# A streaming encoder layer on eight cores: another order of its first transfers, the first up-projection weights loaded during the mixer, and the down-projection weights loaded once

## The edit

Four things change. **SyncE's first transfers** come in another order: four x tiles and the gain of the first norm, then the constants and a small piece of `bc` (g_v, with a semaphore of its own), then tile 4; tile 5 waits for the third block of w_in, tile 6 for the fourth, and the rest of `bc` and tiles 7 and 8 follow. **w_o** is issued by GpSimd behind its block 0, not behind w_in. **w_up 0 to 2** of the first half are issued behind GpSimd's block 4, those of the second half at the end of the first half's products; for this `gp2` and `junk2` move into `bc`, and gp2 is loaded once, after the last `dve_mn`. **w_down** is loaded in the first half only.

```diff
--- before.py
+++ after.py
@@ -144,9 +144,9 @@
     accl = [cb.take([128, 480], F32) for _ in range(NSET)]
     gT = cb.take([128, 24, GCOLS], BF16)
     ident = cb.take([128, 128], F32)
-    cc_ = Carve(wup0)
-    gp2 = cc_.take([128, D], F32)
-    junk2 = [cc_.take([128, D], BF16) for _ in range(2)]
+
+    gp2 = bc[:, 0:D]
+    junk2 = [bc[:, 1024 + 512 * i:1536 + 512 * i].bitcast(BF16) for i in range(2)]
     cc2 = Carve(acc0)
     t2 = [cc2.take([128, D], F32) for _ in range(2)]
 
...
@@ -271,13 +271,21 @@
         sp.dma_start(out=y_d[t, :, :], in_=x1[:, t % 9, :]).then_inc(m_y[t % 9], 16)
 
     def sp_program():
-        for t in range(9):
+        for t in range(4):
             sp_load(t)
             if t == 0:
                 sp.dma_start(out=bc[:, 0:1024], in_=bc_d[:, 0:1024]).then_inc(m_gpre, 16)
-                sp.dma_start(out=cst[:], in_=cst_d[:, :]).then_inc(m_cst, 16)
-            if t == 3:
-                sp.dma_start(out=bc[:, 1024:KBS], in_=bc_d[:, 1024:KBS]).then_inc(m_bc, 16)
+        sp.dma_start(out=cst[:], in_=cst_d[:, :]).then_inc(m_cst, 16)
+        sp.dma_start(out=bc[:, BC_GV:BC_GV + 512], in_=bc_d[:, BC_GV:BC_GV + 512]).then_inc(m_gv, 16)
+
+        sp_load(4)
+        sp.wait_ge(m_win[2], 16)
+        sp_load(5)
+        sp.wait_ge(m_win[3], 16)
+        sp_load(6)
+        sp.dma_start(out=bc[:, BC_GP1:KBS], in_=bc_d[:, BC_GP1:KBS]).then_inc(m_bc, 16)
+        sp_load(7)
+        sp_load(8)
         for t in range(17):
             sp_store(t)
             if t + 9 < 17:
@@ -292,10 +300,11 @@
         for t in range(8):
             sp_reload(t)
         sp.dma_start(out=ident[:, :], in_=ident_d[:, :]).then_inc(m_id, 16)
+        sp.wait_ge(v_mn, 17)
+        sp.dma_start(out=gp2[:, :], in_=bc_d[:, BC_GP2:BC_GP2 + D]).then_inc(m_gp2, 16)
         for h in range(2):
-            sp.wait_ge(p_up, 144 * (h + 1))
-            sp.dma_start(out=gp2[:, :], in_=bc_d[:, BC_GP2:BC_GP2 + D]).then_inc(m_gp2, 16)
             if h == 0:
+                sp.wait_ge(p_up, 144)
                 sp.wait_ge(v_halo, 1)
                 sp.wait_ge(m_h2, 16 * 9)
                 sp.dma_start(out=hn2T[:, :, 2:HCOLS], in_=h2_d[:, :, :]).then_inc(m_h2l, 16)
@@ -338,6 +347,8 @@
                     ct, o = hh // 2, (hh % 2) * 64
                     pool.dma_start(out=wr_bd[o:o + 64, ct, o:o + 64], in_=wr_d[hh]).then_inc(m_wri, 16)
                     pool.dma_start(out=wi_bd[o:o + 64, ct, o:o + 64], in_=wi_d[hh]).then_inc(m_wri, 16)
+
+    def pool_wo():
         for k2 in range(2):
             pool.dma_start(out=wo_sb[:, 4 * k2:4 * k2 + 4, :], in_=wo_d[:, 4 * k2:4 * k2 + 4, :]).then_inc(m_wo[k2], 16)
 
@@ -345,7 +356,7 @@
 
         t = tiles_of(k)[s]
         if t == 0:
-            pool.wait_ge(m_bc, 16)
+            pool.wait_ge(m_gv, 16)
         pool.wait_ge(a_vn, t + 1)
         if k > 0:
             pool.wait_ge(p_s, 4 * k)
@@ -426,16 +437,26 @@
     def pool_a():
         for k in range(7):
             pool_block(k)
+            if k == 0:
+                pool_wo()
+            if k == 4:
+                pool_wup_first()
     def pool_wup(h, j):
-        if j >= 3:
+        if h * 24 + j >= 3:
             pool.wait_ge(p_up, 2 * ((h * 24 + j - 3) * 3 + 3))
         pool.dma_start(out=wup[j % 3][:, :, :].rearrange("p a b -> p (a b)"), in_=wup_d[j, :, :]).then_inc(m_wup[j % 3], 16)
 
+    def pool_wup_first():
+
+        pool.wait_ge(p_v, 17)
+        pool.wait_ge(p_u, 20)
+        pool.wait_ge(p_g, 20)
+        for j in range(3):
+            pool_wup(0, j)
+
     def pool_b(h):
         if h == 0:
 
-            pool.wait_ge(p_u, 20)
-            pool.wait_ge(p_g, 20)
             pool.wait_ge(p_wo, 17)
             pool.wait_ge(p_tr, 34)
             pool.wait_ge(v_mn, 17)
@@ -444,12 +465,10 @@
         else:
             pool.wait_ge(v_t2, 8)
             pool.wait_ge(p_dn, 8)
-        pool_wup(h, 0)
-        pool_wup(h, 1)
         for j in range(24):
-            if j + 2 < 24:
+            if 0 < j < 22:
                 pool_wup(h, j + 2)
-            if j < 12:
+            if h == 0 and j < 12:
                 pool.dma_start(out=wdn_sb[:, 2 * j:2 * j + 2, :], in_=wdn_d[:, 2 * j:2 * j + 2, :]).then_inc(m_wdn[j], 16)
             for p, (t0, n) in enumerate(PIECES):
                 u = (h * 24 + j) * 3 + p
@@ -462,6 +481,9 @@
                     sl = al[:, n + 2:n + 134].rearrange("p (a b) -> p a b", a=2)[:, :, 0:64]
                     pool.tensor_tensor(out=gT[:, j, NPH:NPH + NSS].rearrange("p (a b) -> p a b", a=2), in0=sg, in1=sl,
                                        op=ALU.mult).then_inc(l_gs, 1)
+        if h == 0:
+            for j in range(3):
+                pool_wup(1, j)
 
     def pool_c(h):
         for t in TILES[h]:
@@ -751,8 +773,8 @@
                 pe.wait_ge(v_t2, t - 1)
             for nh in range(2):
                 for c in range(24):
-                    if t == TILES[h][0] and nh == 0 and c % 2 == 0:
-                        pe.wait_ge(m_wdn[c // 2], 16 * (h + 1))
+                    if t == 0 and nh == 0 and c % 2 == 0:
+                        pe.wait_ge(m_wdn[c // 2], 16)
                     m = pe.matmul(B[4 + 2 * (t % 2) + nh][:, :], lhsT=gT[:, c, c0:c0 + 128],
                                   rhs=wdn_sb[:, c, nh * 512:(nh + 1) * 512], start=(c == 0), stop=(c == 23))
             m.then_inc(p_dn, 1)
@@ -1206,6 +1228,8 @@
         dve.wait_ge(a_rm, t + 1)
         if t > 0:
             dve.wait_ge(l_x1, t)
+        if t == 0:
+            dve.wait_ge(m_bc, 16)
         dve.scalar_tensor_tensor(out=mixn[:, :], in0=WO[:, :], scalar=SM(k, "rm", s), in1=bc[:, BC_GP1:BC_GP1 + D], op0=ALU.mult,
                                  op1=ALU.mult).then_inc(v_mn, 1)
 
@@ -1303,7 +1327,6 @@
         dve_hn1(3)
         dve_setup2()
         dve_cs()
-        dve.wait_ge(m_bc, 16)
         for k in range(7):
             dve_block(k)
     def dve_b(h):
@@ -1337,7 +1360,7 @@
         dve.wait_ge(l_g, 72 * (h + 1))
         if h == 1:
             dve.wait_ge(l_gs, 24)
-        dve.wait_ge(m_gp2, 16 * (h + 1))
+        dve.wait_ge(m_gp2, 16)
         for t in TILES[h]:
             dve.wait_ge(a_rf, t + 1)
             if t - TILES[h][0] >= 2:
```

## What the kernel has to compute

```python
def layer(x, ...):
    hn = rmsnorm(x, g_pre1)
    z = hn @ w_in                       # 1024 -> 2048: gate_a, xa, u, v
    xa_c, new_conv = causal_dwconv(xa, conv_prev, w_conv_a, b_conv_a)
    h, h_last = rg_lru(xa_c, ...)       # recurrence along time
    ya = rmsnorm(h * gelu(gate_a), g_out_a)
    vn = layernorm(v, g_v, b_v)
    yb = rmsnorm(spatial_gate(u, vn, w_s, b_s), g_out_b)
    mix = concat([ya, yb]) @ w_o
    x = x + rmsnorm(mix, g_post1)
    hn2 = rmsnorm(x, g_pre2)
    up = hn2 @ w_up                     # 1024 -> 6144
    upc, new_ffn = causal_dwconv(up, ffn_prev, w_conv_f, b_conv_f)
    f = (gelu(upc[..., :D_FF]) * upc[..., D_FF:]) @ w_down   # 3072 -> 1024
    x = x + rmsnorm(f, g_post2)
```

## Where the time went without the edit

| | |
|---|---|
| median of 3 runs | 1056.79 us (1054.6 to 1058.49) |
| the profiled execution, its own time | 1051.79 us |
| its span on the slowest core (core 3) | 1050.7 us |
| spans of all eight cores | 1039.1 to 1050.7 us |
| granted TensorE clock, mean of a core | 0.915 to 0.925 of full |
| TensorE busy with matmuls | 838.9 us, 80% |
| VectorE, ScalarE, GpSimd busy | 60%, 48%, 36% |

### One profiled run, no edit

How to read it: one execution, slowest core, us unless ns; L and a number is a source line. 1 busy time by engine, 2 the same in 40 slices (tenths; PEclk the granted TensorE clock), 3 DMA queues, 4 the chain that set the end, 5 groups by cost and what they waited for, 6 DMA issues and landing times.

```text
span 1050.7 us, 16182 instructions; the slowest of 8 cores (1039.1 to 1050.7 us)
## 1 busy us (share of the span) xinstructions
PE 838.9 (80%) x4978; PEld 465.2 (44%) x4978; DVE 625.8 (60%) x1076; ACT 509.1 (48%) x944; POOL 373.6 (36%) x388
## 2 busy tenths in 40 slices
PE   0376787777688656339999998995899999989996
PEld 0122333333333233116666664442577777754442
DVE  3246869869868766418888883010588778870110
ACT  2036657747636646307767772111566666651111
POOL 6032235325324423105554441222255544440212
PEclk9978898999889768559999999998899999998999
DMA  9970002202200211189996544224677754310111
GB/s 220 176 112 5 1 1 88 74 1 81 81 1 21 91 38 63 61 198 168 150 152 100 81 62 131 108 93 111 116 132 125 124 89 71 62 41 21 60 41 67
DMA packets 39028, 89.67 MB, mean 85 GB/s; under 512 B 14496, under 2 KB 18976, under 8 KB 38560
## 3 DMA queue, kind: packets, MB, share of 16 engines
q0 software_dynamic: 17456, 44.38, 28.0%
q1 hardware_dynamic: 21488, 44.26, 12.8%
HBM read 112.38 MB, written 20.62 MB: 127 GB/s over the span
## 4 chain that ended last, share of the span: by engine, by line
PE 64%; DVE 13%; issue 7%; ACT 7%; DMA 6%; POOL 2%; DVEq 0%; ACTq 0%; another core or an unknown queue 0%; SPq 0%; POOLq 0%
PE ps L732 33%; PE ps L756 17%; PE ps L495 6%; DMA sb_r<-w_in 4%; PE ps L607 3%; DVE sb_arena L1144 3%; DVE sb_arena L1201 3%; PE ps L736 2%; DMA sb_arena<-w_up 2%; DVE sb_arena L1086 1%; ACT sb_arena L892 1%; ACT sb_arena L881 1%; DVE sb_sm L1104 1%; POOL sb_x L387 1%; PE ps L727 1%
## 5 line engine op out<-in xcount | busy, mean ns | idle before, releaser
L732 PE MATMUL ps<-sb_hn2T,sb_arena 128*128 128x343 bf16 (+1 forms) x2304 | 352.7, 311 | 32.6 <-DMA sb_arena<-w_up 32.6
L1322 DVE SCALAR_TENSOR_TENSOR sb_arena<-ps,sb_cst,sb_arena 128x341 f32<-128x341 f32 (+2 forms) x576 | 305.7, 589 | 98.7 <-ACT sb_arena L1021 98.4
L732 PEld LDWEIGHTS ps<-sb_hn2T,sb_arena 128*128 128x128 bf16 x2304 | 223.5, 99 | 141.9 <-issue 33.3
L1021 ACT ACTIVATE sb_arena<-ps,sb_cst 128x341 f32<-128x341 f32 (+2 forms) x288 | 188.6, 655 | 160.9 <-PE ps L732 91.2
L459 POOL TENSOR_TENSOR sb_arena<-sb_arena 128x342 bf16<-128x342 f32 x144 | 131.2, 911 | 220.7 <-ACT sb_arena L999 160.6
L756 PE MATMUL ps<-sb_r,sb_arena 128*128 128x512 bf16 x816 | 180.9, 386 | 8.8 <-POOL sb_arena L463 5.0
L495 PE MATMUL ps<-sb_arena,sb_r 128*128 128x512 bf16 (+1 forms) x480 | 116.2, 393 | 42.9 <-ACT sb_arena L830 22.6
L756 PEld LDWEIGHTS ps<-sb_r,sb_arena 128*128 128x128 bf16 x816 | 80.8, 99 | 108.5 <-issue 15.1
L1345 DVE SCALAR_TENSOR_TENSOR sb_arena<-ps,sb_smf,sb_arena 128x1024 f32<-128x1024 f32 x17 | 21.8, 1284 | 169.0 <-ACT sb_smf L1040 169.0
L471 POOL TENSOR_TENSOR sb_x<-sb_arena,sb_x 128x1024 f32<-128x1024 f32 x17 | 39.8, 2343 | 153.4 <-DVE sb_arena L1345 153.4
L1033 ACT ACTIVATE sb_arena<-ps 128x1024 bf16<-128x1024 f32 x17 | 17.4, 1024 | 155.7 <-PE ps L756 155.7
(11 more groups left out here) (128 smaller groups left out, 823.0 us busy)
## 6 DMA issues: line engine op xcount, KB each, us to landing
sb_arena<-w_up POOLq DMA_DIRECT2D x48, 512.0 KB, 7.0
y<-sb_x SPq DMA_DIRECT2D x34, 512.0 KB, 2.7
sb_r<-w_down POOLq DMA_DIRECT2D x24, 512.0 KB, 10.0
sb_x<-x SPq DMA_DIRECT2D x17, 512.0 KB, 3.8
sb_x<-y SPq DMA_DIRECT2D x17, 512.0 KB, 7.4
sb_r<-w_in POOLq DMA_DIRECT2D x4, 1024.0 KB, 43.5
h<-sb_arena SPq DMA_DIRECT2D x9, 256.0 KB, 2.8
sb_hn2T<-h SPq DMA_DIRECT2D x1, 2304.0 KB, 12.4
```

The source lines that it names most:

```text
L732: m = pe.matmul(bk[:, 0:n + 2], lhsT=wup[j % 3][:, kt, hb * 128:(hb + 1) * 128], rhs=hn2T[:, kt, t0:t0 + n + 2], start=(kt == 0), stop=(kt ...
L1021: act.activation(out=acc[:, 0:nq], in_=B[2 * (u % NSET) + i][:, 0:nq], func=AF.Identity, scale=C("wcf", 1, cc * 3), bias=C("bcf", 1, cc)). ...
L1322: dve.scalar_tensor_tensor(out=acc[:, 0:nq], in0=bk[:, tap:tap + nq], scalar=C("wcf", 1, cc * 3 + tap), in1=acc[:, 0:nq], op0=ALU.mult, op ...
```

## Expected

Bounds: DMA at the start, a chain through all engines in the mixer, TensorE in the feed-forward halves; only holes between stages give time. 8.1 - 1 + 16.5 - 1 + 11.7 = 34.3 us off the 1056.79 median: 1022 us, range 1013 to 1034.

## Timing with the edit

New time over old: 0.972, so faster.

Median 1026.49 us (1024.85 to 1044.13, four runs) against 1055.69 for four runs of the kernel before on the same chip; ratio 0.972, 95% interval 0.9679 to 0.9762. The profiled execution took 1025.97 us with a span of 1024.9 on core 7 (all cores 1016.1 to 1024.9). The forecast was 1022 for the median, range 1013 to 1034.

What follows compares the result with a forecast made beforehand.

Steps and rivals of the forecast that it cites:

- The start: First transfers: 3.15 MB less ahead of w_in block 1, which comes 9.6 us earlier; net gain 8.1 us.
- w_out: w_o issued behind GpSimd's block 0 lands 15.7 us later; TensorE waits 4.2 us, price 1 us.
- the slack before u(1,0): Mixer, between the end of w_o's products and u(1,0): about 3.1 us of the w_o wait vanish there.
- its own pace: Rival: w_o loads at w_in's pace, 22.2 us, costing 7.6 us, so 1029 us in all; chance 0.13.
- descriptors held up by VectorE: Rival: VectorE's eight products, 7.42 us, hold up the w_o loads, so 1030 us in all; chance 0.04.
- 51 us: Rival: w_o lands near 174 us, TensorE waits 51 us, price 48, so 1069 us in all; chance 0.02.
- The end of the mixer: Before the first up-projection: w_up is in place, TensorE starts at 448.3 instead of 464.80, gaining 16.5 us.
- ScalarE's wait for the vns store: First up-projection's start: covered by TensorE's first three units in its bank pairs; without the cover about 5 us.
- The first up-projection: The fourth w_up load, issued behind GpSimd's first three products, lands 0 to 1.6 us late; counted as -1 us.
- The turn: First down-projection to second up-projection: TensorE starts at 727.8 instead of 739.50, gaining 11.7 us.
- The clock: At the turn, TensorE may restart before its granted clock falls; counted 0, with up to +2 us.
- w_down twice: Second half: dropping the 12 repeated w_down loads (6.3 MB) gains nothing, as they hid behind matmuls that never waited.

Runs made afterwards that it cites:

- win_gate: The changed kernel with w_in blocks 2 and 3 issued only once block 0 has landed; ratio 0.9665 to the kernel before.
- wo_old: The changed kernel with w_out issued right behind w_in again; ratio 0.9712 to the kernel before, median 1027.82 us.
- wri_late: The changed kernel with the 16 small w_r and w_i loads issued behind w_in block 3 instead of between blocks 1 and 2; ratio 0.9709 to the kernel before.
- wdn_spread: The changed kernel with the twelve w_down loads issued at every second pair of the first up-projection; ratio 0.9699 to the kernel before.
- turn_old: The changed kernel with the second half's first three w_up loads issued at the turn, as before; ratio 0.9802 to the kernel before.

## Looking back

### Why the prediction was right, and where not

The median, 1026.49, lies 4.5 us over the 1022 and well inside the range. For the profiled execution the sum had 1017.5 and it took 1025.97. The parts:

**The start: right by the runs (8.1 against 9.5 to 11), with a failed step in it.** I had the transfers ahead of block 1 priced at 3.04 us a megabyte, as if the queue delivered block after block, and so put block 1 at 41 us and the remaining wait, 3.6 us, at block 3. By my own mark (wrong if w_in lands after 48 us) this failed: block 1 was waited for until 49.31, and block 3 never. What the runs showed in its place: when block 1 lands depends on what is outstanding behind it. With blocks 2 and 3 held back (win_gate) TensorE's product on block 1 came 7.7 us earlier, at 41.1. That this is also the time of my sum is luck, as the sum was made for a kernel with nothing held back. Some 9 us did reach the first work (33.56 against 42.38), but not the block wanted next. Shared engine time is the likely reason but not the whole, as blocks 2 and 3 came earlier too. What a byte costs also differs at the start from the whole run: from 25 to 40 us the engines were busy 1.18 for (125 + 112 + 146) x 5 us = 1.9 MB, which is 17.6 / 1.9 = 9.2 us per megabyte, against 6.63 for the casting queue over the whole kernel. Many of the small loads of w_r and w_i lie in that stretch, so it is not the price of w_in alone.

The rule of the Trainium skill that I cited there ("DMA: Bandwidth & Descriptors", section "Queues, rings and completion order", turns between queues) is about different queues, and all of w_in stands in one. The same section says that a queue row has a ring of its own on each DMA engine; by that a block is complete only when the slowest engine has passed it, while quicker ones are already at the next block. The busy shares of 0.62 and 0.38 from 45 to 55 us, with blocks 1 to 3 still to land when it begins, agree with it; that the engines were uneven was not measured by itself.

**w_out: right in time and price, with its slack in another place.** It landed 13.5 us after issue (15.7 forecast), and the mean wait was 3.8 (4.2). I had let 3.1 of it vanish in the slack before u(1,0). On core 7 the gap from w_out's end to that product is 135.66 - 132.61 = 3.05 us where the earlier trace rows has 4.71, so only 1.65 vanished there. The rest was made up by the second tile's product (102.9 us after xa, as before), which leaves 0 to 1 us against the 1.1 counted; the times agree (wo_old 0.9712, wri_late 0.9709, in one group). The rivals on w_out (its own pace, 22 us; descriptors held up by VectorE; 51 us) all fell with the 13.5.

**The end of the mixer: right.** TensorE starts 0.54 us behind the hn2 copy (447.89 + 0.69 to 449.12; I had said within 0.3). The 16.5 had been read from the core that ended last; the mean is 15.5. ScalarE's wait for the vns store was covered as said (GpSimd's 10.96 us wait ends at 454.14, TensorE runs on for 23.17 us). No run takes this prefetch away by itself. What the times leave for it, with the w_up waits behind it in the sum, is 19.3 to 20.4 less the 9.0 of the turn, 10 to 11 us, where the stages show 15.5 - 2.4 = 13.1.

**The first up-projection: mis-sized.** I counted -1 for the fourth w_up load. The stretch is 2.4 us longer, 1.7 of it in waits for w_up, and my mark (stalls for w_up more than once) was passed on core 7, at 473.75 and 481.91. The step that failed is that only the fourth load meets the reloads. The w_down loads, one a pair from 454 on and nowhere in my sum, hold the engines at full share until the backlog is waited for again; wdn_spread took most of it away.

**The turn: right in kind, 10.2 for 11.7** (9.0 by the runs of turn_old). TensorE starts 0.36 us behind the last product of VectorE (0.3 forecast). Here too the slowest core's hole stood for the mean. The clock gave nothing back, as counted: it was still at full when TensorE resumed after 3.72 us, and then stood at 0.50 from 716 to 718, the lower of its two levels, 1.2 GHz, and at 0.65 on average in the 2 us behind. The first 32 products took 6.50 us on core 7, and 6.48 behind the long hole of the earlier trace rows.

**w_down twice: right, nothing.**

Together: the start was undersized by 1.4 to 3 us and the rest oversized: 16.5 + 11.7 - 1 - 1 = 26.2 us forecast against 19.3 to 20.4 measured (1 - 0.9818; 0.991 - 0.9717). The two errors hid each other in part, so the closeness of the median owes something to luck. By stages the hole, the turn, the up-projection and the rest add up to 15.5 + 10.2 - 2.4 + 1 = 24.3 us, more than the times give. The mixer, which my sum took as unchanged, was 4.5 us longer on average in the profile, and this would fill the gap; but four of the six kernels with w_out early have it too, in whole or in part (means of 394.0 to 396.2), and its cause stays open.

### What to carry to other kernels

A transfer that is needed first is not protected by being issued first: holding the next blocks back until the first had landed brought the second 7.7 us earlier. When a prefetch closes a hole, price what now runs in the hole's place at the same time: reloads in a burst and weights at every step keep the DMA engines full for as long as the denser of the two lasts. Read the size of a hole as a mean over the cores, and not on the core that ended last, whose two holes were here 0.6 and 1.3 us longer than the mean. And before a wait is charged to the time, look at whether the work some 20 us behind it is late at all.

### What the runs showed of the hardware that I had not expected

With almost only casting loads in flight, small ones among them, the DMA engines stood at a busy share of 1.18 from 25 to 40 us and moved only 112 to 146 GB/s; in the full stretch of the earlier trace rows they moved 171 at 1.02, and from 455 to 476 in the changed kernel 224 to 257. They stood at 0.38 from 50 to 55 us although two blocks of w_in were still to land, the last at 62.0. A w_up load that was issued 9.5 us before it was wanted came late in a burst of 4.2 MB, even where its own stream needed 0.47 of the engines. And the granted clock fell after TensorE had gone back to work: it was idle for 3.72 us, had the full clock for the first 1.1 us of work, and then half.
